# Delta-rule heads on one core: the second form of the inverse by transposes, single items on VectorE, modulation loads on the sync queue, whole tiles on GpSimd

**Profile.** The page is one execution under the profiler, slowest core; times in us unless marked ns, Lnnn a source line. Parts: engine busy times, 40 slices in busy tenths (PEclk is TensorE's granted clock), DMA queues, the critical chain, the costliest instruction groups (busy, mean ns, idle before and its releaser), DMA issues.

```text
span 2240.6 us, 30921 instructions
## 1 busy us (share of the span) xinstructions
PE 2170.1 (97%) x10664; PEld 1788.9 (80%) x10664; DVE 1329.0 (59%) x1870; ACT 861.5 (38%) x1360; POOL 544.4 (24%) x571
## 2 busy tenths in 40 slices
PE   5899999999999999999999999999899999999998
PEld 4788888888888878888888888888777777888886
DVE  6767766676735454344456656544688867565531
ACT  3332333233323223232224555432466645545322
POOL 0478777877760030000110000012000000000011
PEclk8999999999999999999999999999999999999999
DMA  7333333333333323333332333333211123333332
GB/s 281 95 109 103 94 102 99 103 103 102 99 99 104 122 76 106 101 94 92 93 96 78 111 96 94 96 92 93 66 56 49 53 78 93 94 94 101 89 97 71
DMA packets 352577, 216.97 MB, mean 97 GB/s; under 512 B 8648, under 2 KB 342914, under 8 KB 350979
## 3 DMA queue, kind: packets, MB, share of 16 engines
q1 hardware_dynamic: 344019, 188.47, 28.7%
q0 software_dynamic: 7968, 27.27, 4.1%
q10 hardware_dynamic: 528, 0.40, 0.1%
HBM read 211.92 MB, written 4.19 MB: 96 GB/s over the span
## 4 chain that ended last, share of the span: by engine, by line
PE 81%; DVE 9%; issue 4%; POOL 2%; ACT 2%; DMA 1%; SPq 1%; DVEq 0%; POOLq 0%; ACTq 0%
PE ps L2057 23%; PE ps L2059 23%; PE ps L2058 23%; PE ps L2230 5%; PE ps L2084 2%; DVE w_lo L1218 2%; POOL ada_w L642 1%; DMA ada<-w_ada 1%; DVE a_t_lo L1950 1%; ACT at_swap L1121 1%; DVE gd_u_t L1515 1%; DVE a_sb L1974 1%; DMA raw<-w_in 0%; PE ps L2526 0%; DVE small L1941 0%
## 5 line engine op out<-in xcount | busy, mean ns | idle before, releaser
L2057 PE MATMUL ps<-h_hi,w_hi 128*128 128x512 f32 x1896 | 769.3, 406 | 10.5 <-DVE h_lo L1282 5.5
L2059 PE MATMUL ps<-h_hi,w_lo 128*128 128x512 f32 x1896 | 742.5, 392 | 0.0
L2058 PE MATMUL ps<-h_lo,w_hi 128*128 128x512 f32 x1896 | 741.5, 391 | 0.0
L1218 DVE TENSOR_TENSOR w_lo<-raw,w_hi 128x1024 fp32r<-128x1024 f32 x336 | 449.2, 1338 | 364.7 <-ACT w_hi L735 364.2
L735 ACT ACTIVATE w_hi<-raw 128x1024 fp32r<-128x1024 f32 x336 | 355.4, 1058 | 629.3 <-PE ps L2059 594.7
L2057 PEld LDWEIGHTS ps<-h_hi,w_hi 128*128 128x128 f32 x1896 | 358.6, 189 | 82.2 <-issue 14.2
L2059 PEld LDWEIGHTS ps<-h_hi,w_lo 128*128 128x128 f32 x1896 | 357.4, 188 | 77.9
L2058 PEld LDWEIGHTS ps<-h_lo,w_hi 128*128 128x128 f32 x1896 | 358.9, 189 | 64.8
L2057 PE MATMUL ps<-act_hi,w_hi 128*128 128x512 f32 x528 | 208.6, 395 | 0.0
L2059 PE MATMUL ps<-act_hi,w_lo 128*128 128x512 f32 x528 | 207.0, 392 | 0.0
L2058 PE MATMUL ps<-act_lo,w_hi 128*128 128x512 f32 x528 | 204.9, 388 | 0.0
(11 more groups left out here) (358 smaller groups left out, 2863.0 us busy)
## 6 DMA issues: line engine op xcount, KB each, us to landing
raw<-ffn_w_up SPq DMA_DIRECT2D x88, 512.0 KB, 3.8
raw<-w_in SPq DMA_DIRECT2D x72, 512.0 KB, 3.8
raw<-w_ffn_in SPq DMA_DIRECT2D x44, 512.0 KB, 3.8
ada_w<-w_ada POOLq DMA_DIRECT2D x64, 256.0 KB, 3.4
raw<-ffn_w_down SPq DMA_DIRECT2D x32, 512.0 KB, 3.7
raw<-diff_w_qkv SPq DMA_DIRECT2D x24, 512.0 KB, 3.7
ada<-w_ada SPq DMA_DIRECT2D x8, 1024.0 KB, 13.2
ada_w<-w_ada_f POOLq DMA_DIRECT2D x32, 256.0 KB, 3.3
```

The source lines that it names most:

```text
L1218: nc.vector.tensor_tensor(w_lo[:, tile.slot], raw[:, tile.raw], w_hi[:, tile.slot].bitcast(F32), SUB)\
L2057: nc.tensor.matmul(dst, w_hi[:, tile.slot, k], hi, start=first, stop=False)
L2058: nc.tensor.matmul(dst, w_hi[:, tile.slot, k], lo, start=False, stop=False)
L2059: return nc.tensor.matmul(dst, w_lo[:, tile.slot, k], hi, start=False, stop=last)
```

**Old kernel.**

| what | value |
|---|---|
| median of 3 executions | 2242.24 us (2239.04 to 2243.74) |
| profiled execution, its own time | 2242.73 us |
| its span | 2240.6 us |
| TensorE busy | 2170.1 us, 97% |
| VectorE busy | 1329.0 us, 59% |
| ScalarE busy | 861.5 us, 38% |
| GpSimd busy | 544.4 us, 24% |
| granted TensorE clock, mean | 0.99 |
| 230 to 302 us (one head), TensorE busy | 70.74 of 72.00 us |
| the same, VectorE, ScalarE, GpSimd | 51.33, 23.46, 56.09 us |
| VectorE's split of a tile (L1218), mean | 1338 ns |
| GpSimd's addition of 128x256 (L642), mean | 898 ns |
| DMA rate in the first slice of 40 | 281 GB/s |

**Computes.**

```python
mod = silu(c) @ w_ada + b_ada            # modulation vectors; columns are computed beside the heads
q, k, v, z = convs(h @ w_in)             # per head: 512 x 128 each, causal convolution of 4 taps, SiLU
L = masked(beta * decay * (k @ k.T))     # per chunk, 128 x 128, strictly triangular
U = inverse(I - L)                       # by doubling: six levels, blocks of 2, 4, ... 64
for chunk in range(4):
    v_new = U @ (beta * v) - (U @ (beta * exp(g) * k)) @ state
    o = (q * exp(g)) @ state + (q @ k.T * decay) @ v_new
    state = exp(g_last) * state + k_dec.T @ v_new
```

**Modification.** At the levels 1 to 5, u of the level before is made by transposing x instead of by a product, right after y; only the last level's u is still a product. VectorE's work between the steps of the chain (taps, SiLU, splits, short convolution) is spread in single items, and k_beg moves to level 3. The modulation weights are loaded as whole tiles of 512 KB by the sync engine, between the tiles of w_in, and GpSimd works on whole tiles. Some buffers change places.

```diff
 for _n in range(LEVELS):
     _x = [f"x{_n}"] if _n < LEVELS - 1 else []
-    PE_STEPS += [f"y{_n}"] + _x + [f"u{_n}"]
+    PE_STEPS += [f"y{_n}"] + ([f"u{_n - 1}"] if _n else []) + _x
     ACT_STEPS += [f"u{_n}"]
-    DVE_STEPS += [f"y{_n}"] + (["kbeg_scale", "v_beta", "k_beg"] if _n == 0 else ["q_sum"] if _n == 1 else []) + _x
-    DVE_STEPS += ["k_dec"] if _n == 0 else []
-PE_STEPS += ["w"]
+    DVE_STEPS += [f"y{_n}"] + (["kbeg_scale", "v_beta"] if _n == 0 else ["q_sum"] if _n == 1 else []) + _x
+    DVE_STEPS += ["k_dec"] if _n == 0 else ["k_beg"] if _n == 3 else []
+PE_STEPS += [f"u{LEVELS - 1}", "w"]
...
+            def head_tile(t, i):
+
+                c = (SCC0, Q0 + P, K0 + P, V0 + P, SCX0, SCB0, GA0, Z0 + P)[t]
+                load(HEAD.tile(t, i), cols(w_in, i * P + c))
+
+            def last_tile(t):
+
+                first = (SCC0, SCX0, SCB0, GA0)
+                load(LAST.tile(t, 0), cols(w_in, (H - 1) * P + first[t] if t < 4 else GB0 + (t - 4) * P))
+
+            def ada_load(h, j, i, done):
+
+                sp.wait_ge(ada_own, 24 * i + 4 * done + 5)
+                sp.dma_start(ada_w[:, j % 2], ada_tile(h, j)).then_inc(ada_land[j % 2], 16)
+
...
+            with sp.Fori(0, H - 2) as i:
+
+                head_tile(6, i)
+                head_tile(7, i)
+                ada_load(i, 2, i, 0)
+                ada_load(i, 3, i, 1)
+                head_tile(0, i + 1)
+                ada_load(i, 4, i, 2)
+                head_tile(1, i + 1)
+                ada_load(i, 5, i, 3)
+                ada_load(i + 1, 0, i, 4)
+                head_tile(2, i + 1)
+                ada_load(i + 1, 1, i, 5)
+                for t in (3, 4, 5):
+                    head_tile(t, i + 1)
...
+            h = H - 1
+            for t in range(3, 12):
+                last_tile(t)
+                if t >= 7 and t < 11:
+                    ada_load(h, t - 5, h, t - 7)
...
+                def modulation(j):
+
+                    w = ada_w[:, j % 2]
+                    pool.wait_ge(ada_land[j % 2], 48 * h + 16 * (j // 2 + 1))
+                    add(w, w, cact[:, 1, :].unsqueeze(2).to_broadcast([P, KD, P]), MULT)
+                    add(w[:, 0:4], w[:, 0:4], w[:, 4:8])
                     add(w[:, 0:2], w[:, 0:2], w[:, 2:4])
-                    add(w[:, 0] if half else ada_s[:, j], w[:, 0], w[:, 1])
-                    if half:
-                        add(ada_s[:, j], ada_s[:, j], w[:, 0])
-                    if j < 5:
-                        ada_load(h, j + 1, half)
-                    elif more:
-                        ada_load(h + 1, 0, half)
-
-
-                modulation(0, 0)
+                    add(ada_s[:, j], w[:, 0], w[:, 1])
...
                     nc.gpsimd.tensor_tensor(chunks(low_part[n % 2][:]), chunks(gd["low"][:]), every(masks[:, n]), MULT)\
                       .then_inc(g_pool, 1)
                     if n >= 1:
-                        modulation((n + 1) // 2, (n + 1) % 2)
-                for n in range(LEVELS + 1, 12):
-                    modulation(n // 2, n % 2)
+                        modulation(n - 1)
+                modulation(LEVELS - 1)
...
+                if more:
+
+                    after_dve("q_g")
+                    conv_tap(stage, 1, i, 0, h + 1)
                 for n in range(LEVELS):
                     after_pe(f"u{n}")
                     nc.scalar.activation(gd["u_t"][:], bank(6), ACT.Copy).then_inc(g_act, 1)
 
-                    if more and n == 0:
-
-                        after_dve("q_g")
-                        conv_tap(stage, 1, i, 0, h + 1)
-                        ahead(1)
+                    if more and n in (0, 2, 4):
+                        ahead(n // 2 + 1)
                     if more and n == 1:
                         conv_tanh(stage, 1, i, 0, h + 1)
                         conv_tap(stage, 2, i, 1, h + 1)
-                        ahead(2)
-                    if more and n == 2:
+                    if more and n == 3:
                         conv_tanh(stage, 2, i, 1, h + 1)
-                    if more and n == 3:
                         conv_tap(stage, 3, i, 2, h + 1)
-                        ahead(3)
-                    if more and n == 4:
+                    if more and n == LEVELS - 1:
                         conv_tanh(stage, 3, i, 2, h + 1)
-                    if more and n == LEVELS - 1:
                         ahead(4)
...
-                        own("kbeg_scale")
-                        nc.vector.tensor_tensor(chunks(gd["k_beg"][:]), chunks(bank(2)), spread(col4(S_KBEG)), MULT)\
-                          .then_inc(g_dve, 1)
                     if more and n == 1:
-                        conv_taps(stage, 1, i, 0, h + 1)
+                        conv_taps(stage, 1, i, 0, h + 1, (1,))
                     if more and n == 2:
-                        conv_silu(0, h + 1)
+                        ahead(1)
                     if more and n == 3:
+                        conv_taps(stage, 2, i, 1, h + 1, (2,))
+                    if more and n == 4:
                         ahead(2)
-                    if more and n == 4:
-                        conv_taps(stage, 3, i, 2, h + 1)
+                    if more and n == LEVELS - 1:
+                        conv_taps(stage, 3, i, 2, h + 1, (2, 3))
+                        short_in()
+                        conv_silu(2, h + 1)
...
+                    if n == 3:
+                        own("kbeg_scale")
+                        nc.vector.tensor_tensor(chunks(gd["k_beg"][:]), chunks(bank(2)), spread(col4(S_KBEG)), MULT)\
+                          .then_inc(g_dve, 1)
                     if more and n == 1:
-                        ahead(1)
+                        conv_taps(stage, 1, i, 0, h + 1, (2, 3))
                     if more and n == 2:
-                        conv_taps(stage, 2, i, 1, h + 1)
+                        conv_silu(0, h + 1)
+                        conv_taps(stage, 2, i, 1, h + 1, (1,))
                     if more and n == 3:
+                        conv_taps(stage, 2, i, 1, h + 1, (3,))
+                    if more and n == 4:
                         conv_silu(1, h + 1)
-                    if more and n == 4:
-                        ahead(3)
+                        conv_taps(stage, 3, i, 2, h + 1, (1,))
...
-                if more:
-                    conv_silu(2, h + 1)
-                    short_conv()
                 for n in range(NC):
                     after_pe(f"v_new{n}")
                     nc.vector.tensor_copy(part(gd["y_t"], n), part(bank(2), n)).then_inc(g_dve, 1)
                     if more and n == 0:
+                        ahead(3)
+                    if more and n == 1:
+                        short_tap(2)
+                    if more and n == 2:
                         ahead(4)
+                    if more and n == 3:
+                        ahead(5)
                     if n < NC - 1:
                         after_pe(f"o{n}")
                         if n == 0:
@@ -1592,9 +1639,11 @@
                         else:
                             nc.vector.scalar_tensor_tensor(state[:], state[:], small[:, S_ELAST + n:S_ELAST + n + 1],
                                                            part(bank(4), 0), MULT, ADD).then_inc(g_dve, 1)
+                    if more and n == 0:
+                        short_tap(0)
+                        short_tap(1)
                     if more and n == 1:
                         short_gate()
-                        ahead(5)
...
                         after_act("x_pairs")
                     by_chunk(4, low_part[n % 2], x_t).then_inc(g_pe, 1)
-                    fill(f"x{n}")
-                    if n == LEVELS - 1:
-                        fill(f"u{n}")
+                    if n:
+                        by_chunk(6, x_t, None, True).then_inc(g_pe, 1)
+                    fill(f"x{n}" if n < LEVELS - 1 else f"u{n}")
                     after_dve(f"y{n}")
                     if n:
                         after_act(f"u{n - 1}")
                     if n < LEVELS - 1:
                         by_chunk(5, u_t, y_t).then_inc(g_pe, 1)
-                    by_chunk(6, y_t, u_t).then_inc(g_pe, 1)
+                    else:
+                        by_chunk(6, y_t, u_t).then_inc(g_pe, 1)
                 fill("w")
                 after_act(f"u{LEVELS - 1}")
                 if stage is HEAD:

```

More of the change, by code:

```diff
@@ L342, in block_kernel @@
         ga_t = sb("ga_t", [P, KD, T], at=end - 16384)
-        names = ["q_s", "k_s", "v_s", "z_g", "th", "cc", "dec", "low_d", "low", "qk_t", "q_g", "u_t", "x_t",
-                 "y_t", "k_beg", "k_dec", "v_b", "q_sq", "dia"]
+        names = ["q_s", "k_s", "v_s", "z_g", "th", "cc", "dec", "low_d", "low", "q_g", "u_t", "x_t",
+                 "y_t", "k_beg", "k_dec", "v_b", "dia"]
         gd = {n: sb("gd_" + n, [P, T], at=work + 2048 * j) for j, n in enumerate(names)}
-        gd["cx"] = gd["th"]
+        gd["qk_t"] = gd["dec"]
```

(101 more changed lines are left out.)

**Forecast.** TensorE was taken to bound the heads (about 70.9 of each 72 us busy). Waits less savings, 7 x (4.9 - 2.2 - 0.5) - 2.7 = +13 us, gave 2255 us, range 2219 to 2268 us.

**After the run.** The edit cost 1.6% of the run time.

The changed kernel takes 2276.77 us (median of four; three lie from 2275.84 to 2276.97, and one at 4253.92 was disturbed and is left out of the ratio), the kernel before 2240.64 us: a ratio of 1.0163, 95% interval 1.0135 to 1.0192. It is slower by about 36 us. The profiled execution took 2275.84 us, its span is 2274.0 us, 33.4 us more than before.

What follows compares the result with a forecast made beforehand.

Steps and rivals of the forecast that it cites:

- The wait before y4: Loop heads: modulation tile 2's load stands behind head tile 7, mask4 comes at 14.4 us, TensorE waits some 4.4 us.
- the sum: Whole kernel: 7 x (4.9 - 2.2 - 0.5) - 2.7 = +13 us, giving 2255 us.
- The wait for mask5: Loop heads: 0.7 us more wait, as tile 3 and a mask take 5.8 us against a level of 5.0.
- VectorE's single items: Each head: shorter single items remove about half a microsecond of TensorE's present waits.
- The transposes: Each head: five products become four transposes each, saving 0.45 x 5 = 2.2 us, 18 us over eight heads.
- the last head: Last head: wider levels, so no wait for masks; entered in the sum as -2.7 us.

**Why the prediction was wrong in size, and right in direction and main cause.**

The main cause of the slowdown is the order of the sync queue: modulation loads share it with the weight loads, and each waits for what stands ahead. With nothing else changed than one weight load of each loop head put behind two modulation loads, the kernel took 2234.25 us in place of 2276.77; with the first loads reordered as well, 2226.03 us, below the 2238.4 us of the kernel before.

- **The wait before y4**, TensorE's product of level 4, which needs GpSimd's mask4. The prediction followed the load of modulation tile 2 behind head tile 7, which waits for a split that VectorE makes after y2, and gave TensorE 4.4 us of wait in each loop head (4.9 us went into the sum for this wait and the one for mask5, put at 0.7 us, which add up to 5.1). The trace shows 4.96 us, seven times. The load went out 3.8 us after y2 started (3.0 forecast) and was used at 8.9 us (8.6), and y4 started at 15.0 us (14.4). The DMA page of the Trainium skill, DMA: Bandwidth & Descriptors, section Issuing engines are not separate DMA queues, says that DMAs from several engines run on the same DMA engines and that spreading the issue saves only the sequencer's time. The trace agrees as far as the transfers go (a head tile landed in 3.9 us, in 3.8 before); what the shared sequencer cost here was its waits, 9.3 us between the buffer being free and the load going out.
- **The clock, left out of the sum.** After the gaps of 4.8 to 5.1 us the granted clock was 0.50 to 0.61 for 3.7 us, and y4, its transposes and the fill up to x4 took 1.5 to 2.6 us longer: 13.9 us over seven heads. This is the largest missing term inside the loop.
- **The wait for mask5** was forecast at 0.7 us and is 0.2 us in all seven heads together: in the third head y5 came 6.9 us after y4 at the slower clock, and GpSimd's mask5 started 6.8 us after mask4. It did exist underneath. With the queue in order it was 1.4 us in each of seven heads, since from one mask to the next, with a whole tile between, GpSimd took 6.0 to 7.3 us with VectorE beside it, where 5.8 was reckoned, and a level is 5.0.
- **VectorE's single items** were put at 0.5 us a head. With the queue in order and products kept, loop heads took 70.7 us against 72.3 before, 1.5 us less (GpSimd's whole tiles and ScalarE's new order are included there).
- **The transposes** were priced at 2.2 us a head, right for TensorE's list and only reached where nothing else binds. Alone in the kernel before they gave nothing (2241.69 against 2238.37 us): VectorE copied x late, and TensorE waited 0.9 us for it twice a head. With the rest of the change and the queue in order they gave 3.3 us in all, since the shorter level ran into the mask; with the last mask moved ahead of a modulation tile the kernel fell by another 12.1 us, to 2213.95 us, and a loop head with transposes (68.4 us) was 2.4 us shorter than one with products (70.7 us).
- **The step that failed: the sum took the loss from the seven loop heads alone.** It put nothing ahead of the first head and booked the last head as a gain of 2.7 us, 13 us in all. The trace has 20.2 us lost in the loop heads, where 15.4 was forecast, 7.6 us ahead of the first head and 5.4 us in the last one: of the 20 us or so that the sum was short, 7.6 and 8.1 us lie outside the loop. That the loop came within 4.8 us is in part luck: the cost of the clock, 2.0 us a head, was missing, but the savings were also put too low, at 2.7 us a head against 3.9 (2.4 for the transposes and 1.5 for the rest, with the waits gone).
- **Ahead of the first head** the first modulation loads wait for the end of VectorE's decay links at 76.3 us, head tile 2 stands behind them and lands 7 us later than ScalarE wants it, and the bank that TensorE needs is released by ScalarE behind that tile's split. It was the same blocking that the prediction had found in the loop, in a part of the same diff. Moving this one load took 8.2 us away.
- **The last head** waited for no mask, as forecast, but lost time elsewhere. With products kept and the queue in order it still took 79.3 us up to the modulation's transposes, 4.3 more than before, while with the transposes alone it took 75.5: most of the loss comes with the rest of the change. One part of it, 2.2 us of wait for a bank, appears in every kernel in which the change's transposes meet ScalarE's old place for the gate, not in the one with products; with the gate moved it was gone, without a difference in time that the runs can resolve. The other, 2.3 us of wait before x1 and a clock of 0.53 behind it, is there with products too (1.8 us), so the transposes don't make it. The timeline shows VectorE's instructions from SBUF to SBUF longer beside GpSimd's longer ones: one of the short convolution took 1.86 us (0.59 before), two taps 2.80 (1.97). No run took this apart, so that cause is read, not shown, and the cause of the last head's loss stays open in this part.

On this last point the Trainium skill, SBUF — State Buffer, section Who interferes with whom, says that a VectorE instruction with two SBUF inputs contends with a GpSimd instruction that reads SBUF, while one with at most one SBUF input, outside the two-port modes, doesn't. The traces agree: VectorE's addition of the identity, from PSUM and SBUF, took 0.68 or 0.69 us throughout, while the product of two SBUF tiles took 1.75 us beside a GpSimd mask of 1.72 us, where the later masks of that head took 1.27 to 1.29 us.

**What to carry to other kernels.**

A load moved to a queue that has loads of its own inherits the waits of everything ahead of it: for each moved load, write down when its buffer is free and when the wait in front of it ends, in the prologue and the last turn as well as in the loop. When TensorE's list is shortened, the other engines' cadence (here a mask and a modulation tile, and VectorE's bundled taps) has to fit the new level, or the saving shows up as a wait. And a wait of several microseconds of TensorE is to be priced with the lower clock behind it, here another 40% of it.

**What the runs showed of the hardware.**

- The granted clock fell after the gaps of 4.8 to 5.1 us in the loop (0.50 to 0.61) and of 10.7 us ahead of the heads (0.50). A gap of 3.4 us in the same place of the kernel before was followed by a clock of 1.00. A gap of 2.3 us in the last head was followed by 0.50 in one kernel and by 1.00 in another with the same gap:

```profile
582.00:584.80 2.80, 0.53 (x3) 0.10 (x1) 2.76 (x4) 0.72 (x1) 2.48 (x4) 1.00 0.00 0
584.80:588.00 3.20, 3.18 (x12) 2.89 (x13) 3.20 (x4) 0.00 (x0) 1.10 (x1) 0.50 0.00 0
```

```profile
598.00:600.60 2.60, 0.39 (x2) 0.00 (x0) 2.56 (x4) 0.59 (x1) 2.29 (x4) 1.00 0.00 0
600.60:604.00 3.40, 3.31 (x19) 2.90 (x20) 3.40 (x5) 0.00 (x0) 1.17 (x1) 1.00 0.01 0
```

  The first two lines are the kernel with the last mask moved (busy times of TensorE, its weight loads, VectorE, ScalarE and GpSimd; then clock, DMA share and GB/s), the last two the kernel with both loads reordered. The stretch from y1 to y2 took 10.5 us in the one and 8.9 us in the other. The length of the gap alone does not tell them apart.
- A float32 product of 128x128x128 runs as two matmul instructions and a transpose as one, with 0.11 us from start to start. The Trainium skill, TensorE: Matmul & The Clock Gate, Part 4, gives about 275 ns as the length of a 128x128 transpose inside a kernel (bf16); the trace agrees for float32: the transposes have a median of 273 ns, which is their way through the pipeline, and follow one another every 0.11 us.
